# One level of Strassen's algorithm in the projections of a hybrid decoder step

### What does this kernel compute?

```python
proj = x @ p['w_in']                       # 264 x 1024 by 1024 x 5888
q, k, v, xr, yr, ga, gb = split(proj)      # widths 1024, 128, 128, 1280, 1280, 1024, 1024
o_attn, nk, nv = attend(q, k, v, sinks)    # 16 heads of 64, window 128
y_rnn = rglru_branch(xr, ...) * gelu(yr)
merged = sigmoid(ga) * (o_attn @ w_attn_out) + sigmoid(gb) * (y_rnn @ w_rnn_out)   # K = 1024, K = 1280
x = layer_norm(ALPHA * x + merged @ w_out)
x = layer_norm(ALPHA * x + moe(x))         # top 4 of 32 experts
```

### Which lines change?

The q projection, both merge gates, the attention output and six of the eight tiles of the recurrent output are computed block by block, a block being 256 output features (two tiles). Weight block and activations are each cut in quarters, over the contraction and over output features or tokens (132 each), and seven products of quarters take the place of eight. GpSimd makes the sums of weight quarters (four operations per block, one in place in the ring's slot), VectorE the sums of token quarters (four operations, once for each of the three inputs) and the joins of the seven products, which lie in three PSUM banks; ScalarE copies the first product out. The q scale moves to the keys, the recurrence's work is spread between the joins, and the prefetch of four expert pairs moves from chunks 28 to 31 onto 31 to 34.

```diff
+HT = T // 2
+QK = KD // 2
+RK = RT // 2
+PRODUCTS = 7
...
-    section("q", 0, D)
+    split_section("q", 0, D)
...
-    section("ga", off_ga, D)
-    section("gb", off_gb, D)
+    split_section("ga", off_ga, D)
+    split_section("gb", off_gb, D)
...
+    order += [("sample", 2), ("block", 4), ("sample", 3), ("block", 5), ("sample", 4)]
+    order += [("block", j) for j in range(6, 12)]
...
-        CH_ATT, CH_RNN = 24, 28
+        CH_ATT, CH_RNN = 24, 31
...
+            def split_weights(j):                                   # GpSimd
+                a11, a12, a21, a22 = quarters(j)
+                s1, s2, s4 = weight_sums(j)
+                block_loaded(pool, j)
+                if j > 0:
+                    pool.wait_ge(product_done, PRODUCTS * j - 1)
+                pool.tensor_tensor(s1, a21, a22, ALU.add).then_inc(w_summed, 1)
+                pool.wait_ge(w_summed, 4 * j + 1)
+                pool.tensor_tensor(a21, a11, a21, ALU.subtract).then_inc(w_summed, 1)
+                pool.tensor_tensor(s2, s1, a11, ALU.subtract).then_inc(w_summed, 1)
+                pool.wait_ge(w_summed, 4 * j + 3)
+                if j > 0:
+                    pool.wait_ge(product_done, PRODUCTS * j)
+                pool.tensor_tensor(s4, a12, s2, ALU.subtract).then_inc(w_summed, 1)
...
+            def multiply(j, x, sums, summed, value):                # TensorE
+                k = x.shape[1] // 2
+                b11, b21, b22 = x[:, 0:k, 0:HT], x[:, k:2 * k, 0:HT], x[:, k:2 * k, HT:T]
+                t1, t2, t3, t4 = sums
+                a11, a12, s3, a22 = quarters(j)
+                s1, s2, s4 = weight_sums(j)
+                both, third = banks_of(j)
+                def product(to, w, b):
+                    for i in range(k):
+                        last = pe.matmul(to, w[:, i, :], b[:, i, :], start=i == 0, stop=i == k - 1)
+                    last.then_inc(product_done, 1)
+                block_loaded(pe, j)
+                if j >= 2:
+                    pe.wait_ge(block_joined, j - 1)
+                product(both[:, 0, HT:T], a11, b11)
+                product(both[:, 0, 0:HT], a12, b21)
+                pe.wait_ge(summed, value)
+                product(third[:, HT:T], a22, t4)
+                pe.wait_ge(w_summed, 4 * j + 2)
+                product(both[:, 1, T:T + HT], s3, t3)
+                pe.wait_ge(w_summed, 4 * j + 3)
+                product(both[:, 1, 0:HT], s2, t2)
+                product(both[:, 1, HT:T], s1, t1)
+                pe.wait_ge(w_summed, 4 * j + 4)
+                product(third[:, 0:HT], s4, b22)
...
+            for j in range(12, 16):
+                multiply(j, oT, O_SUMS, o_summed, 4)
...
+            pe.wait_ge(y_rnn_ready, 1)
+            for j in range(16, 19):
+                multiply(j, yr, Y_SUMS, y_summed, 4)
...
+            def join(j, out):                                       # VectorE
+                o = out.rearrange("p (i t) -> p i t", i=4)
+                both, third = banks_of(j)
+                dve.wait_ge(first_copied, j + 1)
+                dve.wait_ge(product_done, PRODUCTS * (j + 1))
+                link(dve.tensor_tensor(o[:, 0:4:3, :], first[:, j % 2, :].unsqueeze(1).broadcast_to([P, 2, HT]),
+                                       both[:, :, 0:HT], ALU.add))
+                link(dve.tensor_tensor(o[:, 1:3, :], o[:, 3, :].unsqueeze(1).broadcast_to([P, 2, HT]),
+                                       both[:, 1, HT:HT + T].rearrange("p (i t) -> p i t", i=2), ALU.add))
+                link(dve.tensor_tensor(o[:, 3, :], o[:, 2, :], both[:, 1, HT:T], ALU.add))
+                return dve.tensor_tensor(out[:, HT:HT + T], out[:, HT:HT + T], third[:, 0:T], ALU.add)
...
-                link(dve.reciprocal(den[:, :, :], den[:, :, :]))
+                for n in range(n0, n1):
+                    link(dve.reciprocal(den[:, n, :], den[:, n, :]))
```

More of the change, by code:

```diff
@@ L124, in section, with split_section @@
                 tiles.append((names, 2 * i + half, len(chunks) - 1, half))
+    blocks = []
+    def split_section(name, base, width):
+        for i, c in enumerate(cols(base, width)):
+            chunks.append(("win", c[1] // 256))
+            blocks.append((name, i, len(chunks) - 1))
     section("kv", off_k, 2 * KVW)
-    section("q", 0, D)
+    split_section("q", 0, D)
     section("xr", off_xr, DR)
@@ L148, in plan @@
             order.append(placed[name, idx])
+    order += [("sample", 2), ("block", 4), ("sample", 3), ("block", 5), ("sample", 4)]
+    order += [("block", j) for j in range(6, 12)]
     assert step == NPAIR + 2
     n_tiles_chunks = len(chunks)
-    chunks += [("wao", 256 * i) for i in range(4)] + [("wro", P * i) for i in range(8)]
+    blocks += [("ao", i, len(chunks) + i) for i in range(4)]
+    chunks += [("wao", 256 * i) for i in range(4)]
+    blocks += [("ro", i, len(chunks) + 2 * i) for i in range(3)]
+    chunks += [("wro", P * i) for i in range(8)]
     chunks += [("wout", i) for i in range(4)] + [("ln1", 0)]
-    return chunks, tiles, order, n_tiles_chunks
+    return chunks, tiles, blocks, order, n_tiles_chunks
 def build(nc, a):
-    chunks, tiles, order, NPC = plan()
+    chunks, tiles, blocks, order, NPC = plan()
     NCH = len(chunks)
@@ L160, in build @@
     NT1 = len(tiles)
-    N_GATES = max(n for n in range(NT1) if tiles[n][0] == "i") + 1
+    block_of = {c: j for j, (_, _, c) in enumerate(blocks)}
     def flat(name):
@@ L434, in loads, with quarters, weight_sums, banks_of @@
             return sum(2 if chunks[x][0] == "ln1" else 1 for x in range(c % RING, c + 1, RING))
+        XT = tsum[:, 0:4 * QK * HT].rearrange("p (i k t) -> p i k t", i=4, k=QK)
+        OT = osum[:, :, :].rearrange("p i (k t) -> p i k t", k=QK)
+        YT = tsum[:, :].rearrange("p (i k t) -> p i k t", i=4, k=RK)
+        X_SUMS = (XT[:, 0], XT[:, 1], XT[:, 2], XT[:, 3])
+        O_SUMS = (oT[:, 0:QK, HT:T], OT[:, 0], OT[:, 1], OT[:, 2])
+        Y_SUMS = (YT[:, 0], YT[:, 1], YT[:, 2], YT[:, 3])
+        def quarters(j):
+            name, _, c = blocks[j]
+            if name == "ro":
+                w, w2 = (slot(x)[:, 0:DR].rearrange("p (k n) -> p k n", k=RT) for x in (c, c + 1))
+                return w[:, 0:RK], w[:, RK:RT], w2[:, 0:RK], w2[:, RK:RT]
+            w = slot(c).rearrange("p (k n) -> p k n", k=KD)
+            return w[:, 0:QK, 0:P], w[:, QK:KD, 0:P], w[:, 0:QK, P:2 * P], w[:, QK:KD, P:2 * P]
+        def weight_sums(j):
+            k = RK if blocks[j][0] == "ro" else QK
+            return tuple(wsplit[:, i, 0:k * P].rearrange("p (k n) -> p k n", k=k) for i in range(3))
+        def banks_of(j):
+            return (pair[0], bank[2]) if j % 2 == 0 else (pair[2], bank[3])
+        def block_loaded(e, j):
+            name, _, c = blocks[j]
+            chunk_ready(e, c)
+            if name == "ro":
+                chunk_ready(e, c + 1)
         def chunk_ready(e, c):
@@ L641, in _ @@
         def _(pool):
-            pool.wait_ge(tile_done, 4)
+            def split_weights(j):
[12 more added lines that the diff above has]
+                pool.tensor_tensor(s4, a12, s2, ALU.subtract).then_inc(w_summed, 1)
+            for j in range(4):
+                split_weights(j)
             pool.dma_start(a["o_ks"][0, :, 0:WIN - 1], a["cache_k"][0, :, 1:WIN]).then_inc(s_out, 16)
@@ L653, in _ @@
             pool.dma_start(a["o_kT"], kT[:, P:T]).then_inc(kv_stored, 16)
-            pool.wait_ge(pack_ready, 1)
-            pool.dma_start(a["o_pack"], pack[:, :, :].rearrange("p n c -> p (n c)")).then_inc(pack_stored, 16)
+            for j in range(4, len(blocks)):
+                split_weights(j)
             pool.wait_ge(kv_stored, 48)
@@ L688, in exps, with copy_first @@
                 last.then_inc(exps_done, 1)
+            def copy_first(j):
+                both, _ = banks_of(j)
+                act.wait_ge(product_done, PRODUCTS * j + 2)
+                act.activation(first[:, j % 2, :], both[:, 0, HT:T], ACT.Copy).then_inc(first_copied, 1)
             for what, n in order:
-                if what == "tile":
+                if what == "block" and n < 4:
+                    copy_first(n)
+                elif what == "tile":
                     name, idx, _, _ = tiles[n]
@@ L734, in _ @@
                         exps(n)
[L735 to L753, removed]
                 elif what == "sexp":
@@ L768, in _ @@
             act.wait_ge(tile_evac, NT1)
-            act.activation(ga[:, :, :], ga[:, :, :], ACT.Sigmoid).then_inc(gates_done, 1)
-            act.activation(gb[:, :, :], gb[:, :, :], ACT.Sigmoid).then_inc(gates_done, 1)
+            act.activation(rg[:, :, :], rg[:, :, :], ACT.Sigmoid).then_inc(gates_done, 1)
+            copy_first(4)
+            act.wait_ge(gates_done, 1)
+            act.wait_ge(lam_ready, 1)
+            for n_ in range(RT):
+                act.activation(sg[:, n_, :], rg[:, n_, :], ACT.Tanh, scale=lamt[:, 7, n_:n_ + 1]).then_inc(tanh_done, 1)
@@ new lines, in _ @@
```

(133 more changed lines are left out.)

138 lines of the change are left out of this document (60 added, 78 removed).

### What did one profiled run look like?

One profiled execution on the slowest core, in us unless ns is written; L12 is line 12 of the kernel. 1 busy time (PEld: TensorE's weight loads), 2 busy tenths in 40 slices (PEclk: granted clock), 3 DMA queues, 4 the chain that ended last, 5 costly groups with the idle time before them and its releaser, 6 DMA issues.

```text
span 1236.6 us, 14913 instructions
## 1 busy us (share of the span) xinstructions
PE 1205.2 (97%) x6419; PEld 582.3 (47%) x6419; DVE 374.3 (30%) x843; ACT 197.3 (16%) x425; POOL 4.6 (0%) x12
## 2 busy tenths in 40 slices
PE   9999999999999999999999999999999999999996
PEld 8888888867333333333333333333333333333332
DVE  1467076135322222222222232222222222222223
ACT  1244372001111000011111000110110110000002
POOL 0000000000000000000000000000000000000000
PEclk9999999999899999999999999999999999999999
DMA  9722455973899999999999999999999999999994
GB/s 366 249 100 90 170 205 185 321 277 139 306 421 430 430 432 429 428 431 431 429 430 431 430 430 430 430 430 431 431 430 428 431 431 430 430 431 431 429 429 181
DMA packets 55121, 452.10 MB, mean 366 GB/s; under 512 B 5792, under 2 KB 24512, under 8 KB 27000
## 3 DMA queue, kind: packets, MB, share of 16 engines
q1 hardware_dynamic: 54352, 448.70, 87.6%
q0 software_dynamic: 272, 1.37, 0.3%
q10 hardware_dynamic: 432, 1.08, 0.2%
HBM read 449.70 MB, written 2.54 MB: 366 GB/s over the span
## 4 chain that ended last, share of the span: by engine, by line
PE 76%; DMA 23%; DVE 1%; issue 0%; ACT 0%; SPq 0%; DVEq 0%
PE pair L1218 24%; PE pair L1263 14%; PE pair L957 13%; DMA slots<-in_w_up 12%; DMA raw<-in_w_up 10%; PE pair L1024 5%; PE pair L1165 4%; PE pair L1291 3%; PE pair L1179 1%; PE pair L1206 1%; PE pair L1248 1%; PE pair L1043 1%; PE pair L1050 1%; PE pair L1194 1%; PE pair L952 1%; PE pair L934 1%
## 5 line engine op out<-in xcount | busy, mean ns | idle before, releaser
L1218 PE MATMUL pair<-slots,xg 128*64 128x512 f32 x1424 | 320.5, 595 | 10.3 <-DMA slots<-in_w_up 10.0
L1218 PEld LDWEIGHTS pair<-slots,xg 128*64 128x64 f32 x1424 | 98.4, 137 | 211.6 <-issue 186.8
L1774 DVE TENSOR_TENSOR xT<-xT,pair 128x528 f32<-128x528 f32 x120 | 76.5, 698 | 396.6 <-PE pair L1291 396.6
L1263 PE MATMUL pair<-slots,at 128*64 128x512 f32 x736 | 167.9, 598 | 0.8 <-ACT at L823 0.8
L957 PE MATMUL pair<-xT,raw 128*128 128x264 f32 x704 | 159.6, 386 | 0.0
L1218 PE MATMUL pair<-raw,xg 128*64 128x512 f32 x624 | 141.1, 595 | 9.1 <-DMA raw<-in_w_up 9.1
L957 PEld LDWEIGHTS pair<-xT,raw 128*128 128x128 f32 x704 | 132.7, 190 | 22.7 <-issue 0.4
L819 ACT ACTIVATE sig<-gsb 128x512 f32<-128x512 f32 x32 | 20.2, 630 | 465.9 <-DVE gsb L1784 465.9
L1263 PEld LDWEIGHTS pair<-slots,at 128*64 128x64 f32 x736 | 48.9, 136 | 92.5 <-issue 80.3
L1218 PEld LDWEIGHTS pair<-raw,xg 128*64 128x64 f32 x624 | 43.1, 137 | 97.8 <-issue 80.3
L1291 PE MATMUL pair<-gt,ysb 64*128 64x264 f32 x496 | 69.4, 409 | 0.0
(11 more groups left out here) (302 smaller groups left out, 834.3 us busy)
## 6 DMA issues: line engine op xcount, KB each, us to landing
slots<-in_w_up SPq DMA_DIRECT2D x89, 2048.0 KB, 28.6
slots<-in_w_down SPq DMA_DIRECT2D x44, 2048.0 KB, 33.1
raw<-in_w_up SPq DMA_DIRECT2D x39, 2048.0 KB, 34.8
raw<-in_w_down SPq DMA_DIRECT2D x18, 2048.0 KB, 37.0
raw<-in_w_tiled SPq DMA_DIRECT2D x22, 1024.0 KB, 5.3
raw<-in_w_rnn_out SPq DMA_DIRECT2D x8, 640.0 KB, 11.6
raw<-in_w_attn_out SPq DMA_DIRECT2D x4, 1024.0 KB, 5.1
raw<-in_w_out_tiled SPq DMA_DIRECT2D x4, 1024.0 KB, 4.7
```

Source lines behind the costliest of these rows:

```text
L1218: last = pe.matmul(to[h * CAP:(h + 1) * CAP, :], xg[:, 2 * (i % 2) + row, i // 2, :], w[:, c:c + 512], start=False, stop=i == UPP - 1 and ...
L1263: last = pe.matmul(DOWN[h * CAP:(h + 1) * CAP, :], at[:, kk, i - UPP, :], w[:, kk * D + h * 512:kk * D + (h + 1) * 512], start=i == UPP an ...
L1774: ins = dve.tensor_tensor(y, y, more, ALU.add)
```

### What were the times without the change?

| what | value |
|---|---|
| median time of three runs | 1238.4 us |
| span of the profiled execution | 1236.6 us |
| TensorE busy | 1205.2 us, 97% |
| weight loads (PEld, beside TensorE) | 582.3 us |
| VectorE busy | 374.3 us, 30% |
| ScalarE busy | 197.3 us, 16% |
| GpSimd busy | 4.6 us |
| TensorE waits for another engine, from 0 to 290 us | 1.7 us |
| VectorE busy from 155 to 200 us | 35.7 of 45 us |
| transfer engines busy, slices 12 to 39 of 40 | 90% or more of each slice |
| granted TensorE clock, mean | 0.994 of full speed |

### What happened to the run time?

The kernel now needs 0.95% more time.

The change made the kernel slower: a median of 1249.82 us (1246.71 to 1251.73 over four runs) beside 1238.36 us (1237.27 to 1238.73), ratio 1.0095, 95% interval 1.0074 to 1.0115. The prediction was 1231 us with 1221 to 1246. The profiled execution of the changed kernel spans 1244.9 us; it is the quickest of its runs.

The account below looks back on a forecast made before the run. TensorE, never resting where the change acts, was taken as the bound: shorter passes save 12.4 us, new waits cost 5 us, net 7 us faster, giving 1231 us, range 1221 to 1246.

Parts of the forecast that it names:

- The price of a pass: TensorE's 132-column passes: 116 ns each with weight load, so a block takes 6.5 us, a recurrent block 8.1 us.
- The feared case of 127 ns: TensorE's 132-column passes take 127 ns or more because weight loads don't hide, eating the whole saving.
- The term for new waits: 5 us charged for the first block behind key/value evacuation, attention outputs behind the scan, and expert prefetch starting later.
- GpSimd's sums are harmless below 1.5 us each: GpSimd's four sums per block: products leave about 1.5 us per sum before TensorE waits, 2.7 times VectorE's 0.56 us.
- VectorE just keeps up: Gate stage: joins of about 1.8 us a block beside reciprocal and multiplies, some 45 of 52 us.
- this wait: Attention outputs wait behind the scan; one of three new waits charged 5 us together.
- the q blocks cost only the first block's wait: At the q blocks, only the first block waiting behind key/value evacuation was listed, within 5 us for all new waits.
- The later expert prefetch: Expert prefetch starts later; one of three new waits charged 5 us together.
- The rival that was named: Strongest way to slower: passes of 127 ns or more plus 8 us GpSimd and VectorE waits, 1246 us; slower's chance 0.26.
- the front part's time carries to the end: The expert phase starts from the merge and shifts with it, so the net 7 us gain carries over.

### Why was the prediction wrong?

The kernel became 11.5 us slower because GpSimd's weight sums and VectorE's operations with two SBUF operands keep each other out on this chip, in float32 as here, and in the q blocks and around the recurrence both engines were given such work at once. With the sums cut to two columns, and VectorE's work the same, the kernel took 1226.1 us: some 23 us less than the change, 11.3 us less than the kernel before. With the sums in place, ten scans took 15.1 us instead of 6, TensorE waited 20.4 us up to the merge, and 5.5 us more went into passes at the lower clock behind those waits.

**The price of a pass was right, on the careful side.** The prediction took 116 ns for a pass of 132 columns with its own weight load, worked out from weight loads at 112 ns and transposes at 117 ns. (Without the 272 ns of a last pass, as it reckoned for the transposes, its row gives 107 ns for the loads.) It measured 112.7 ns, so a block of 56 passes took 6.30 us instead of 7.12 and a recurrent block 7.90 instead of 8.92. Sixteen times 0.82 and three times 1.02 are 16.2 us saved, where 12.4 were forecast. The feared case of 127 ns, with weight loads that don't hide, did not occur.

**The term for new waits failed: 5 us was charged, and 20.4 us of waits and 5.5 us of slow passes came.** The prediction put no price at all on GpSimd and VectorE hindering each other, nor on slow passes behind a wait. Three sub-steps stood behind the 5 us.

- *That GpSimd's sums are harmless below 1.5 us each.* Alone they take 1.27 us, and the limit was sound: with the merge gates plain again TensorE never waited for them. But the limit was held against a time without VectorE. Beside VectorE's 2.9 us multiplies single sums took 2.87, 3.80 and 3.93 us, and TensorE waited 5.5 us for them. The Trainium skill's "GPSIMD Engine Reference", section "3. Performance versus the Vector engine", gives 1.96 times VectorE's time for such an addition; the trace agrees, 1.26 us against 0.61 us in a run of such additions by themselves. The prediction used that figure, and not what the same page says in "1. Specifications", that the two engines contend when VectorE has two SBUF inputs.
- *That VectorE just keeps up, with 45 us of work in a 52 us stage.* The 45 us was short to begin with: VectorE was busy 35.7 us from 155 to 200 us in the kernel before, and eight joins of 1.8 us make it 50. And those durations came from a kernel in which GpSimd did no arithmetic. Beside it the ten scans took 15.1 us, and each of two multiplies 3.8 instead of 2.9 us. The first attention-output join stood behind them, and TensorE waited 8.1 us for it; the prediction named this wait and sized it too small. "SBUF — State Buffer", section "🔬 SBUF: two separate sides" of the Trainium skill, calls the shared port pair an exclusive lock that is held for the whole instruction. The trace agrees: additions that take 4.9 us and 7.5 us apart took 11.3 us together, and the same additions with one operand in PSUM took 4.9 us as before.
- *That the q blocks cost only the first block's wait.* That wait was 0.5 us. The larger one, 4.9 us, was VectorE's queue: 28 ten-element operations stood ahead of the second join and grew, some of them, from 0.17 us to as much as 1.3 us when a GpSimd sum was in flight. Moving them behind the joins gave some 5 us back. The later expert prefetch, also named, cost nothing that shows: TensorE waited 19.0 us for expert weights behind the merge, and 19.1 us before the change.

**The rival that was named was the wrong one.** It stood for a slower kernel and reached 1246 us by passes of 127 ns and 8 us of waits for GpSimd and VectorE; the passes stayed short, and the waits were over twice that.

**VectorE's load was a limit of its own.** With all sums on VectorE, none on GpSimd and the small operations moved, the kernel took 1246.9 us: nothing excluded VectorE then, but TensorE waited 18.4 us for sums. So the merge-gate blocks, beside which the recurrence runs, had no engine to spare for sums; other orders of VectorE's work there were not tried. With those eight blocks plain again and the small operations moved where VectorE idles, the kernel took 1228.3 us with GpSimd's sums and 1227.4 us with VectorE's, which cannot be told apart: some 9 us below the kernel before (ratio 0.9924, 0.9902 to 0.9946, with VectorE's), with eleven blocks in seven products.

**That the front part's time carries to the end was right,** within some 4 us: the merge came 11.9 us later, the profile's span grew by 8.3 and the median by 11.5 us. The difference lies in the granted clock at the start of the expert phase, 0.5 to 0.86 for 15 us before and 1.00 in the profiled execution after. The runs of the changed kernel spread over 5 us, and the three slower ones have a mean granted clock of 0.984 to 0.986 beside 0.992; no trace shows where in them it was lower.

### What carries over to other kernels?

When work moves to GpSimd, list the VectorE operations that run in the same stretch, and add the times of those that read two SBUF tiles (scans among them), or copy or scale one float32 tile, to GpSimd's, as if the two were one engine; two-operand operations with one operand in PSUM, reciprocals and reductions were free here. A trade of matmuls for elementwise work pays where VectorE is idle, not by the share of its busy time over the kernel: the same trade gained in the q, attention-output and recurrent-output stages, once VectorE's small operations were out of the way, and lost beside the recurrence. A long wait of TensorE was paid twice here, by the wait and by the slow passes behind it, so a join that releases PSUM belongs ahead of small operations that nobody waits for.

### What did the runs show of the hardware that was not expected?

- The exclusion is by whole operations and in both directions: a 0.17 us operation took 0.94 us beside a 1.27 us sum, and a 1.27 us sum took 3.93 us beside a multiply. Cutting the sums in quarters brought the scans from 15.1 to 8.0 us, but four quarters cost GpSimd 1.70 us undisturbed where the whole sum cost 1.27.
- A float32 copy, 0.35 us for 512 columns alone (2.8 us over eight), was hit hardest of all, with the scaling: 9.2 us for eight beside six GpSimd additions.
- Passes of 132 columns, each with a float32 128x128 weight load, ran at 112.7 ns, half the 223 ns of 264 columns to within 2%: the loads hid almost fully.
